# Moving the next tile's scores behind the transposes and the value products in each attention step

## The chip, the cores and the metric

The kernel runs on one core of a Trainium2 chip (trn2). The metric is device microseconds (us) of one launch. The engines are TensorE (PE; its weight loads are PEld), VectorE (DVE), ScalarE (ACT), GpSimd (POOL) and SyncE (SP, which issues most DMAs). Each engine works through its own queue in the order of the code; the queues meet at semaphores.

## The reference, cut to what matters

A two-layer encoder trunk over 1024 tokens of width 1024, in float32:

```python
for layer in range(2):
    h = rmsnorm(x, attn_norm[layer])
    x = x + (even_mixer(h, ...) if layer % 2 == 0 else mla_mixer(h, ...))
    h = rmsnorm(x, ffn_norm[layer])
    x = x + swiglu(h, w_gate[layer], w_up[layer], w_down[layer])
return rmsnorm(x, final_norm)

# even_mixer: 8 heads of dilated windows (all keys, with a mask in the bias) and
#             8 heads of a two-dimensional neighbourhood (512 or 768 keys a tile)
# mla_mixer:  16 heads over all 1024 keys, low-rank q and kv, rotary part
# both, per head and per 128 queries:
s = q @ k.T + bias;  p = softmax(s);  o = p @ v
```

## The kernel before, in words

**Tiles, pairs and steps.** Both attentions are cut into 128 tiles (TILES): 16 heads, 8 query blocks of 128 each. Two heads make a pair of 16 steps (NSTEP), so each attention has 8 pairs (PAIRS). Pairs 0 to 3 of the even attention are the dilated heads (here A), with 1024 keys a tile; pairs 4 to 7 (B) have 512 or 768 keys. The second layer's attention (C) has 1024 keys in all pairs. Below, a tile or a step has its number inside its pair: S(4) are the scores of tile 4 of this pair, T(1) the transposes of tile 1.

**The life of a tile x.** 1. Scores S(x) on PE (`scores`, L760) into one of two PSUM buffers psS; they wait until DVE has read S(x-2). 2. Bias, minimum and copy to SBUF on DVE (`bias_scores`, L1306), which wait for the scores and for T(x-3). 3. The exponential with its sum on ACT (`exp_scores`, L1066). 4. Reciprocal on DVE (L1314), normalising on POOL (`normalise`, L617). 5. Transposes T(x) on PE, one for each 128 keys, in two halves into the two banks psT (`turn_scores`, L773); they wait for the normalised tile and, half by half, until DVE has read the same bank of T(x-1). 6. The transposed tile is split in a rounded part (ACT, `keep_p_hi`, L1077) and the rest (DVE, `keep_p_lo`, L1322). 7. Every second step PE multiplies two tiles with the values, V(x,x+1) (`values`, L790). 8. ACT and DVE add the halves of that product (L1085, L1330) and SP stores it (`store_head`, L378).

**Values of a pair.** PE transposes them in two halves, in steps 2 and 3 (`turn_v`, L805, here tv0 and tv1). Of each half ACT takes the rounded part (`keep_v_hi`, L1100) and DVE the rest (`keep_v_lo`, L1336). The first value product of the pair, V(0,1) in step 4, waits for both halves, tv1 for DVE's part of the first.

**Fillers.** The projections for the next pair stand behind each step's other work on PE: in the even attention (`even_product`, L829 to L831) in steps 5 to 15 and in step 0 of the next pair, 12 matmuls each; in C (`c_product`, L954 to L956) in steps 5 to 9, 11, 13 and 15, 3 or 9 matmuls each. Steps 1 to 4 have no filler, and the last pair of each attention has none at all.

**Orders of the other engines.** In step t DVE works through: rest of a value half (steps 3, 4), bias of tile t, the filler's rest, rest of the transposes of tile t-2, sum of a value product, reciprocal of tile t, and in some steps of B the building of the next head's bias table (`build_b`, L1358 and L1360). ACT: the filler's rounded part or the copy of a value projection, rounded part of a value half (steps 3, 4), rounded part of the transposes of tile t-2, half of a value product (odd steps), exponential of tile t. POOL: normalises tile t, then splits weights.

**Last pair.** At step 6 of the last pair SP issues the loads of seven of the eight blocks of finished heads into hT (`early_heads`, L387). In C it waits for the scores of the next to last head to be done (`scored`), since their operands lie in hT. From step 8 on POOL splits four of these blocks in its order between the normalisings (L624, L626), the first of them once all seven have landed.

**The order on PE around the change** (even attention; C has the same with its own fillers and waits):

```python
for t in range(-1, TILES + 3):
    if t + 1 < TILES:
        ...                      # waits for the next pair's operands
        scores(0, t + 1, window_even, even_operands)
    if 2 <= t < TILES + 2:
        turn_scores(0, t - 2, window_even)
    if t >= 4 and t % 2 == 0:
        values(0, (t - 4) // 2, window_even)
    if step in (2, 3) and 0 <= pair < PAIRS:
        turn_v(0, pair, step - 2)
    if filler_even(t):
        even_product(*filler_even(t))
```

Of the kernel before, what the change touches and what calls it, by code (L numbers as in the profile page):

```python
# [33 lines left out]
TILES = PAIRS * NSTEP  # L34
# [95 lines left out]
def filler_even(t):  # L130

    pair, x = (t - 5) // NSTEP + 1, (t - 5) % NSTEP
    if t >= 5 and pair < PAIRS and x < 12:
        return pair, x // 2, x % 2
    return None
# [43 lines left out]
def landed_c(pair):  # L179

    return (12 * PAIRS + 12 * (pair - 1) + 8, 12 * PAIRS + 12 * (pair - 1)) if pair else (12 * PAIRS, 12 * PAIRS)


def free_c(pair, n):

    if pair == 0:
        return 16 * (12 * PAIRS + (4 if n == 5 else 0))
    return 16 * (landed_c(pair)[n not in FIRST_C]
                 + 4 * ((FIRST_C if n in FIRST_C else PLAIN_C[0:2] + (5,)).index(n)))
# [7 lines left out]
def blocks(ap):  # L197
    return ap.rearrange("p (b c) -> p b c", c=P)


def build(nc, x, t5, gains, w_even, rpb, w_even_out, w_odd, w_uq, w_uk, w_uv, w_odd_out, w_gate, w_up,
          w_down, eye, flip, onehot, cos, sin, mask_b, out):
    ctx = ExitStack()
    with ctx:
# [31 lines left out]
        def score(t):  # L236

            return xT[:, t % NSB * SEQ:(t % NSB + 1) * SEQ]
# [453 lines left out]
        def _(pe):  # L692
# [57 lines left out]
            def scores(t0, t, window, operands):  # L750

                k0, nk, _ = window(t)
                if t >= 2:
                    pe.wait_ge(S["biased"], t0 + t - 1)
                q0 = t % QB * P
                ops = operands(t // QB)
                for c in range(0, nk, HALF):
                    w = min(HALF, nk - c)
                    for n, (q, k) in enumerate(ops):
                        mm = pe.matmul(psS[t % 2][:, c:c + w], q[:, q0:q0 + P], k[:, k0 + c:k0 + c + w],  # L760
                                       start=n == 0, stop=n == len(ops) - 1)
                mm.then_inc(S["scored"], 1)

            def turn_scores(t0, t, window):

                nt = window(t)[1] // P
                cut = (nt + 1) // 2
                pe.wait_ge(S["normed"], t0 + t + 1)
                for b, (j0, j1) in enumerate(((0, cut), (cut, nt))):
                    if t:  # L770
                        pe.wait_ge(S["p_lo"], 2 * (t0 + t - 1) + b + 1)
                    for j in range(j0, j1):
                        mm = pe.transpose(psT[b][:, (j - j0) * P:(j - j0 + 1) * P], score(t)[:, j * P:(j + 1) * P],  # L773
                                          flip_t[:, :])
                    mm.then_inc(S["turned"], 1)

            def values(t0, g, window):

                k0, nk, _ = window(2 * g)
                pe.wait_ge(S["p_lo"], 2 * t0 + 4 * g + 4)  # L780
                if g:
                    pe.wait_ge(S["o_sum"], t0 // 2 + g)
                if g % 8 == 0:
                    pe.wait_ge(S["v_lo"], (t0 + 2 * g) // 8 + 2)
                a, b = 2 * g % 3, (2 * g + 1) % 3
                units = slice(a, a + 2) if b == a + 1 else slice(a, None, -2)
                n = 0
                for j in range(nk // P):
                    for s in range(2):
                        mm = pe.matmul(blocks(ps_o[:, 0:256]), vv[:, k0 // P + j, g // 4 % 2, :],  # L790
                                       PT[:, s, j, units, :], start=n == 0, stop=n == 2 * nk // P - 1)
                        n += 1
                mm.then_inc(S["pv"], 1)

            def turn_v(t0, pair, h):

                n = t0 // 8 + 2 * pair + h
                pe.wait_ge(S["v_row"], n + 1)
                if h:
                    pe.wait_ge(S["v_lo"], n)  # L800
                elif pair:
                    pe.wait_ge(S["v_row"], n + 2)
                for j in range(4):
                    o = h * HALF + j * P
                    mm = pe.transpose(ps_p[:, j * P:(j + 1) * P], row[:, o:o + P], eye_t[:, :])  # L805
                mm.then_inc(S["v_turn"], 1)

            def even_product(pair, n, part):

                c, h = n // 2, n % 2  # L810
                if part == 0:
                    pe.wait_ge(S["ws"], at("even", "ws", 2 * (3 * pair + c) + 2))
                    if pair:
                        if n == 0:
                            pe.wait_ge(S["v_lo"], 2 * pair)
                        elif n < 5:
                            pe.wait_ge(S["ev_lo"], 4 * pair + n)
                        else:
                            pe.wait_ge(S["v_row"], 2 * pair + 1)
                    elif n < 4:  # L820
                        pe.wait_ge(S["tc"], at("load", "tc", 6))
                    else:
                        pe.wait_ge(S["sr"], at("norm_a0", "sr", 2))
                o, hi, lo = even_bank(pair, n), even_w(pair, c, 0), even_w(pair, c, 1)
                for k in range(4 * part, 4 * part + 4):
                    if pair == 0 and c == 0:
                        pe.wait_ge(S["nl"], at("norm_a0", "nl", KT * h + k + 1))
                    w = slice(k * P, (k + 1) * P)
                    pe.matmul(o, hi[:, w], h_of(0, k, h), start=k == 0, stop=False)  # L829
                    pe.matmul(o, hi[:, w], h_of(1, k, h), start=False, stop=False)  # L830
                    mm = pe.matmul(o, lo[:, w], h_of(0, k, h), start=False, stop=k == KT - 1)  # L831
                if part:
                    mm.then_inc(S["prod"], 1)
# [7 lines left out]
                even_product(0, n, 1)  # L841
            for t in range(-1, TILES + 3):
                pair, step = t // NSTEP, t % NSTEP
                if t + 1 < TILES:
                    nxt = (t + 1) // NSTEP
                    if (t + 1) % NSTEP == 0:
                        pe.wait_ge(S["ev0"], 16 * 12 * (nxt + 1))
                        pe.wait_ge(S["ev1"], 16 * (12 * nxt + 8))
                    elif t == 0:
                        pe.wait_ge(S["ev_lo"], 4)  # L850
                        pe.wait_ge(S["v_row"], 2)
                    elif (t + 1) % NSTEP == 4:
                        pe.wait_ge(S["ev1"], 16 * 12 * (nxt + 1))
                    scores(0, t + 1, window_even, even_operands)
                if 2 <= t < TILES + 2:
                    turn_scores(0, t - 2, window_even)
                if t >= 4 and t % 2 == 0:
                    values(0, (t - 4) // 2, window_even)
                if step in (2, 3) and 0 <= pair < PAIRS:
                    turn_v(0, pair, step - 2)  # L860
                if filler_even(t):
                    even_product(*filler_even(t))
# [101 lines left out]
                c_product(0, n)  # L964
            for t in range(-1, TILES + 3):
                pair, step = t // NSTEP, t % NSTEP
                if t + 1 < TILES:
                    nxt = (t + 1) // NSTEP
                    if (t + 1) % NSTEP == 0:
                        if t < 0:  # L970
                            pe.wait_ge(S["kr_in"], 160)
                            pe.wait_ge(S["ev2"], 16 * 16)
                            pe.wait_ge(S["ev0"], free_c(0, 5))
                        else:
                            pe.wait_ge(S["ev0"], 16 * landed_c(nxt + 1)[0])
                            pe.wait_ge(S["ev1"], 16 * (landed_c(nxt)[1] + 8))
                    elif t == 0:
                        pe.wait_ge(S["ev_lo"], left_c(0, 5))
                    elif t == 3:
                        pe.wait_ge(S["ev0"], 16 * landed_c(1)[0])  # L980
                    elif (t + 1) % NSTEP == 4:
                        pe.wait_ge(S["ev1"], 16 * landed_c(nxt + 1)[1])
                    scores(TILES, t + 1, window_c, c_operands)
                if 2 <= t < TILES + 2:
                    turn_scores(TILES, t - 2, window_c)
                if t >= 4 and t % 2 == 0:
                    values(TILES, (t - 4) // 2, window_c)
                if step in (2, 3) and 0 <= pair < PAIRS:
                    turn_v(TILES, pair, step - 2)
                if filler_c(t):  # L990
                    c_product(*filler_c(t))
# [564 lines left out]
```

## Time and profile before

| | |
|---|---|
| median of 3 runs | 3047.58 us (3047.16 to 3048.37) |
| the profiled execution's own time | 3047.05 us, span of its trace 3045.3 us |
| PE busy | 2851.3 us, 94% of the span |
| DVE / ACT / POOL busy | 1411.2 / 924.7 / 1019.2 us |
| mean granted TensorE clock | 0.976 of full speed |
| even attention, first scores to last value product | about 81 to 671 us of the span |
| C, first scores to last value product | about 1656 to 2173 us of the span |

Times are microseconds from the start of the span. A row's busy time contains the pipeline of its matmuls, so what a group costs PE is read from its start to the start of the next group. The idle time in brackets on a row is that of the engine before the row, with what ended it.

### The profile page before, as it was taken

What the parts mean: (1) busy time and instruction counts of PE and PEld (TensorE: products, weight loads), DVE (VectorE), ACT (ScalarE), POOL (GpSimd) and SP (SyncE); (2) the same over time, 40 slices, a digit from 0 to 9 for tenths busy, and PEclk for the clock granted to TensorE, in tenths of its full rate; (3) what the DMA queues carried; (4) which work ended last, traced back from release to release, by engine and by line L of the source; (5) the groups of instructions that cost most, each with busy time, mean ns of one, the idle gap of its engine ahead of it and who ended that gap; (6) DMA issues with size and microseconds to landing.
All of it is one profiled execution on the core that took longest, in us unless ns stands there. A gap on an engine that the chain in (4) does not pass through costs nothing.

```text
span 3045.3 us, 38582 instructions
## 1 busy us (share of the span) xinstructions
PE 2851.3 (94%) x14044; PEld 2352.5 (77%) x14044; DVE 1411.2 (46%) x2277; ACT 924.7 (30%) x1686; POOL 1019.2 (33%) x782
## 2 busy tenths in 40 slices
PE   7899999969899999999994999999799999999997
PEld 4788887758588888888763888888676888888885
DVE  5556655561433323233345777777515323233324
ACT  3455544450200010000123666666402010000012
POOL 2333333344332333332321333343442333332332
PEclk9999999989899999999997999999899999999999
DMA  4433334332111111111123344332411111111111
GB/s 134 119 88 96 78 91 95 71 115 74 35 49 48 41 55 48 48 48 48 48 71 91 87 101 112 87 95 76 152 41 42 41 55 48 48 48 48 41 55 62
DMA packets 227320, 215.78 MB, mean 71 GB/s; under 512 B 41721, under 2 KB 187505, under 8 KB 226513
## 3 DMA queue, kind: packets, MB, share of 16 engines
q1 hardware_dynamic: 225543, 200.30, 23.9%
q10 hardware_dynamic: 1667, 14.07, 1.2%
q8 instruction: 62, 1.02, 0.1%
q14 instruction: 48, 0.39, 0.0%
HBM read 145.64 MB, written 17.04 MB: 53 GB/s over the span
## 4 chain that ended last, share of the span: by engine, by line
PE 84%; DVE 6%; ACT 3%; issue 3%; DMA 2%; SPq 1%; POOL 1%; ACTq 0%; DVEq 0%; POOLq 0%
PE psS L703 13%; PE psS L704 13%; PE psS L705 13%; PE psS L760 7%; PE psD L790 7%; PE psD L773 5%; PE psD L899 5%; PE psD L901 5%; PE psD L897 5%; PE psD L829 2%; PE psD L830 2%; PE psD L831 2%; DVE psD L1267 1%; DVE rstd L1262 1%; ACT xT L1066 1%
## 5 line engine op out<-in xcount | busy, mean ns | idle before, releaser
L703 PE MATMUL psS<-hT,W 128*128 128x512 f32 x1376 | 540.0, 392 | 28.8 <-POOL W L576 22.0
L704 PE MATMUL psS<-hT,W 128*128 128x512 f32 x1376 | 536.8, 390 | 0.0
L705 PE MATMUL psS<-hT,W 128*128 128x512 f32 x1376 | 536.5, 390 | 0.0
L617 POOL TENSOR_SCALAR xT<-xT,rden 128x1024 f32<-128x1024 f32 (+2 forms) x256 | 281.2, 1099 | 716.1 <-DVE rden L1314 716.1
L574 POOL CAST W<-stage 128x1024 fp32r<-128x1024 f32 x108 | 111.8, 1035 | 946.1 <-PE psS L705 531.0
L1406 DVE TENSOR_TENSOR row<-psS,row 128x512 f32<-128x512 f32 x88 | 60.8, 691 | 740.0 <-PE psS L705 740.0
L1322 DVE TENSOR_TENSOR pt<-psD,pt 128x512 fp32r<-128x512 f32 (+2 forms) x512 | 303.9, 635 | 201.6 <-ACT pt L1077 201.1
L1077 ACT ACTIVATE pt<-psD 128x512 fp32r<-128x512 f32 (+2 forms) x512 | 258.0, 556 | 266.9 <-PE psD L773 266.1
L703 PEld LDWEIGHTS psS<-hT,W 128*128 128x128 f32 x1376 | 259.1, 188 | 89.7 <-issue 25.9
L1416 DVE TENSOR_TENSOR xT<-psD,xT 128x512 f32<-128x512 f32 x352 | 237.4, 687 | 170.1 <-PE psD L901 170.0
L705 PEld LDWEIGHTS psS<-hT,W 128*128 128x128 f32 x1376 | 259.2, 188 | 54.2
L704 PEld LDWEIGHTS psS<-hT,W 128*128 128x128 f32 x1376 | 259.2, 188 | 53.9 <-issue 0.7
L1306 DVE CUSTOM_DVE_ANT_0 xT<-psS,xT 128x1024 f32<-128x1024 f32 (+2 forms) x256 | 287.4, 1123 | 2.4 <-PE psS L760 1.9
L1066 ACT ACTIVATE xT<-xT,mneg 128x1024 f32<-128x1024 f32 (+2 forms) x256 | 273.3, 1068 | 35.7 <-DVE mneg L1306 35.7
L790 PE MATMUL psD<-pt,vv 128*128 128x256 f32 x1856 | 254.8, 289 | 22.0 <-DVE vv L1336 18.4
L773 PE MATMUL psD<-flip_t,xT 128*128 128x128 f32 x1856 | 248.7, 275 | 14.8 <-POOL xT L617 9.9
L576 POOL TENSOR_TENSOR W<-stage,W 128x1024 fp32r<-128x1024 f32 x108 | 258.6, 2394 | 8.7
L773 PEld LDWEIGHTS psD<-flip_t,xT 128*128 128x128 f32 x1856 | 216.8, 141 | 50.2 <-POOL xT L617 13.3
L790 PEld LDWEIGHTS psD<-pt,vv 128*128 128x128 f32 x1856 | 231.4, 192 | 27.4 <-issue 23.2
L760 PE MATMUL psS<-kq 128*128 128x512 f32 x736 | 199.3, 396 | 31.9 <-DMA hT<-split_x 17.4
L1166 ACT ACTIVATE pt<-row 128x512 fp32r<-128x512 f32 x88 | 55.6, 632 | 454.7 <-DVE row L1406 454.7
L1162 ACT ACT_TABLE_LOAD x22 | 28.2, 1283 | 518.2 <-PE psS L705 518.2
(156 smaller groups left out, 4567.8 us busy)
## 6 DMA issues: line engine op xcount, KB each, us to landing
stage<-in_w_gate SPq DMA_DIRECT2D x44, 512.0 KB, 3.8
stage<-in_w_up SPq DMA_DIRECT2D x44, 512.0 KB, 3.8
stage<-in_w_down SPq DMA_DIRECT2D x44, 512.0 KB, 3.6
kq<-split_x SPq DMA_DIRECT2D x130, 128.0 KB, 2.4
kq<-row SPq DMA_DIRECT2D x126, 128.0 KB, 2.4
xT<-rel_c SPq DMA_DIRECT2D x16, 960.0 KB, 5.6
stage<-in_w_even SPq DMA_DIRECT2D x24, 512.0 KB, 4.0
heads<-o_out SPq DMA_DIRECT2D x128, 64.0 KB, 2.1
```

The lines of the kernel that those rows point to most:

```text
L576: pool.tensor_tensor(lo, src, hi.bitcast(F32), ALU.subtract).then_inc(S["ws"], 1)
L617: pool.tensor_scalar(s, s, rden[:, t % 4:t % 4 + 1], 1.0, ALU.mult, ALU.mult).then_inc(S["normed"], 1)
L703: pe.matmul(o, wop(0, k), rhs(0, k, h), start=n == 0, stop=False)
L704: pe.matmul(o, wop(0, k), rhs(1, k, h), start=False, stop=False)
L705: mm = pe.matmul(o, wop(1, k), rhs(0, k, h), start=False, stop=n == len(ks) - 1)
L760: mm = pe.matmul(psS[t % 2][:, c:c + w], q[:, q0:q0 + P], k[:, k0 + c:k0 + c + w], start=n == 0, stop=n == len(ops) - 1)
L773: mm = pe.transpose(psT[b][:, (j - j0) * P:(j - j0 + 1) * P], score(t)[:, j * P:(j + 1) * P], flip_t[:, :])
L790: mm = pe.matmul(blocks(ps_o[:, 0:256]), vv[:, k0 // P + j, g // 4 % 2, :], PT[:, s, j, units, :], start=n == 0, stop=n == 2 * nk // P - 1)
L1066: sc.activation(s, s, ACT.Exp, bias=mneg[:, t % 4:t % 4 + 1], scale=-1.0, accum_out=den[:, t % 4:t % 4 + 1]).then_inc(S["exped"], 1)
L1077: sc.activation(PT[:, 0, j0:j1, t % 3, :], blocks(psT[b][:, 0:(j1 - j0) * P]), ACT.Copy)\
L1306: ve.tensor_tensor_reduce(score(t)[:, 0:nk], psS[t % 2][:, 0:nk], table(h)[:, off:off + nk], -1.0, BIG, ALU.add, ALU.min, mneg[:, t % 4:t ...
L1322: ve.tensor_tensor(PT[:, 1, j0:j1, t % 3, :], blocks(psT[b][:, 0:(j1 - j0) * P]), PT[:, 0, j0:j1, t % 3, :].bitcast(F32), ALU.subtract).th ...
```

## The change

The call of `scores` with the waits ahead of it moves from the front of the step to behind `turn_scores` and `values`, in the even attention and in C. A step is S(t+1), T(t-2), V, value transposes, filler before, and T(t-2), V, S(t+1), value transposes, filler after. Nothing else is touched; the same instructions are issued, with the same waits.

```diff
             for t in range(-1, TILES + 3):
                 pair, step = t // NSTEP, t % NSTEP
+                if 2 <= t < TILES + 2:
+                    turn_scores(0, t - 2, window_even)
+                if t >= 4 and t % 2 == 0:
+                    values(0, (t - 4) // 2, window_even)
                 if t + 1 < TILES:
                     nxt = (t + 1) // NSTEP
...
                     scores(0, t + 1, window_even, even_operands)
-                if 2 <= t < TILES + 2:
-                    turn_scores(0, t - 2, window_even)
-                if t >= 4 and t % 2 == 0:
-                    values(0, (t - 4) // 2, window_even)
                 if step in (2, 3) and 0 <= pair < PAIRS:
                     turn_v(0, pair, step - 2)
                 if filler_even(t):
...
             for t in range(-1, TILES + 3):
                 pair, step = t // NSTEP, t % NSTEP
+                if 2 <= t < TILES + 2:
+                    turn_scores(TILES, t - 2, window_c)
+                if t >= 4 and t % 2 == 0:
+                    values(TILES, (t - 4) // 2, window_c)
                 if t + 1 < TILES:
                     nxt = (t + 1) // NSTEP
...
                     scores(TILES, t + 1, window_c, c_operands)
-                if 2 <= t < TILES + 2:
-                    turn_scores(TILES, t - 2, window_c)
-                if t >= 4 and t % 2 == 0:
-                    values(TILES, (t - 4) // 2, window_c)
```

## Rows read from the trace of the kernel before

**Rows 1.** The page's chain of waits: shares of the span by engine.
```profile
PE 84%; DVE 6%; ACT 3%; issue 3%; DMA 2%; SPq 1%; POOL 1%; ACTq 0%; DVEq 0%; POOLq 0%
```
**Rows 2.** Waits of PE: line, waited for: us in total, times, longest.
```profile
PE psD L790 <- DVE vv L1336: 18.4, 15, 2.6
...
PE psD L773 <- POOL xT L617: 9.9, 6, 7.2
...
PE psS L760 <- DVE mneg L1306: 4.7, 12, 0.9
...
PE psD L829 <- DVE split_x L1347: 1.7, 3, 0.6
```
**Rows 3.** Windows in pairs 5, 6 (B): length, busy PE to POOL, clock, DMA.
```profile
489.00:493.00 4.00, 3.63 (x23) 3.27 (x24) 3.84 (x10) 2.56 (x6) 3.51 (x5) 1.00 0.24 73
...
558.00:561.00 3.00, 2.55 (x13) 2.28 (x14) 2.84 (x7) 1.03 (x2) 2.59 (x4) 0.73 0.86 215
561.00:564.00 3.00, 3.00 (x13) 2.60 (x12) 2.04 (x7) 2.28 (x5) 2.29 (x3) 0.70 0.23 52
```
**Rows 4.** Timeline of PE, an A pair, steps 4 and 5.
```profile
177.67 1.21 PE L760 MATMUL psS<-kq 128*128 128x512 f32 x4 [0.42 <-DVE mneg L1306]
...
180.53 2.15 PE L790 MATMUL psD<-pt,vv 128*128 128x256 f32 x16 [0.77 <-DVE vv L1336]
182.51 1.09 PE L760 MATMUL psS<-kq 128*128 128x512 f32 x4
183.44 1.03 PE L773 MATMUL psD<-flip_t,xT 128*128 128x128 f32 x8
```
**Rows 5.** Timeline of DVE and ACT in the same A pair.
```profile
176.39 1.21 DVE L1306 CUSTOM_DVE_ANT_0 xT<-psS,xT 128x1024 f32<-128x1024 f32 x1
...
177.52 0.38 ACT L1085 ACTIVATE o_lo<-psD 64x256 f32<-64x256 f32 x1
...
177.80 1.14 ACT L1066 ACTIVATE xT<-xT,mneg 128x1024 f32<-128x1024 f32 x1
...
179.69 0.69 DVE L1336 TENSOR_TENSOR vv<-psD,vv 128x512 fp32r<-128x512 f32 x1 [0.46 <-ACT vv L1100]
```
**Rows 6.** Timeline of a B pair (pair 4): PE and ACT.
```profile
407.62 0.85 PE L760 MATMUL psS<-kq 128*128 128x512 f32 x4
408.31 1.04 PE L773 MATMUL psD<-flip_t,xT 128*128 128x128 f32 x8
...
416.24 0.94 ACT L1066 ACTIVATE xT<-xT,mneg 128x768 f32<-128x768 f32 x1 [0.18 <-DVE mneg L1306]
...
420.34 1.19 PE L790 MATMUL psD<-pt,vv 128*128 128x256 f32 x8 [2.45 <-DVE vv L1336]
```
**Rows 7.** Timeline of a C pair (pair 1): DVE, ACT, PE.
```profile
1731.80 1.21 DVE L1306 CUSTOM_DVE_ANT_0 xT<-psS,xT 128x1024 f32<-128x1024 f32 x1
...
1732.57 1.09 ACT L1077 ACTIVATE pt<-psD 128x512 fp32r<-128x512 f32 x2 [1.41 <-PE psD L773]
...
1733.96 1.14 ACT L1066 ACTIVATE xT<-xT,mneg 128x1024 f32<-128x1024 f32 x1
...
1736.68 2.15 PE L790 MATMUL psD<-pt,vv 128*128 128x256 f32 x16 [1.08 <-DVE vv L1336]
...
1738.67 1.56 PE L760 MATMUL psS<-hT 128*128 128x512 f32 x6
...
1740.06 1.04 PE L773 MATMUL psD<-flip_t,xT 128*128 128x128 f32 x8
```
**Rows 8.** Timeline of C's last pair: PE, SP's DMA queue, POOL.
```profile
2124.53 2.14 PE L790 MATMUL psD<-pt,vv 128*128 128x256 f32 x16 [0.78 <-DVE vv L1336]
...
2131.49 3.96 SPq L387 DMA_DIRECT2D hT<-heads  x7
...
2143.40 1.04 POOL L624 CAST hT<-hT 128x1024 fp32r<-128x1024 f32 x1 [1.60 <-DMA hT<-heads]
...
2166.63 1.09 PE L773 MATMUL psD<-flip_t,xT 128*128 128x128 f32 x8 [0.82 <-POOL xT L617]
```

## Prediction

> **What bounds the kernel now.** I read the chain of waits first: 84% of it is PE [rows 1], so a change pays or costs only where PE waits, or where its own work grows. Then PE's waits, where the reader is to see how little there is inside the two attentions: V(0,1) waits for DVE's rest of the values 15 times, 18.4 us, nearly once per pair (16 pairs); the transposes wait 9.9 us for POOL, 7.2 of it at one place; the scores wait 4.7 us for DVE; the largest wait of a filler is 1.7 us in three pieces [rows 2]. So the steps with fillers are PE at work, back to back, and the steps 1 to 4 of each pair, which have none, are where the engines behind PE set the pace. The timelines of these steps show what ends each wait: first an A pair [rows 4, 5], then B [rows 6], C [rows 7] and the end of C [rows 8].
>
> **What the change does to the order.** It adds and removes no instruction, so the busy time stays; only waits can change. Without the fillers S,T,V,S,T,V is the same circle as T,V,S, entered elsewhere. What changes is which piece stands between two events. By tv0 (step 2) both orders have issued the same work: S(3), T(0), V and everything before. From tv0 to the first filler (step 5) PE does
>
> before: S(4) T(1) tv1 S(5) T(2) V(0,1) S(6) T(3)
> after: T(1) S(4) tv1 T(2) V(0,1) S(5) T(3) S(6)
>
> Before, S(5) is done while V(0,1) still has to wait; after, it stands behind V(0,1) in PE's queue and can't fill that wait. Behind V(0,1) PE has S, T to do before, and S, T, S after. So **the filler comes later by one S, less whatever V(0,1) gains**. V(0,1) gains only if DVE's rest of the second value half comes earlier. Its chain is: tv0, the first half's ACT and DVE parts, the bias of tile 3 behind them on DVE, the exponential of tile 3, the second half's ACT part behind that on ACT, its DVE part. The new order helps it at one point: T(1) now precedes S(4), so that ACT has the transposes of tile 1 off its queue sooner and starts the exponential of tile 3 right behind the bias.
>
> **The sum, pair by pair.**
> *A, pairs 1 to 3.* S costs 183.44 - 182.51 = 0.93 us [rows 4]. The bias ends at 176.39 + 1.21 = 177.60, and the exponential starts at 177.80, behind the half of a value product of 177.52 [rows 5]. At most 0.2 can be won, some 0.1 of it is the handing over; I take 0.15. V(0,1) follows the DVE part (179.69 + 0.69 = 180.38) at 180.53. Loss 0.93 - 0.15 = 0.8, three times: 2.4 us. The wait of S(5) for the bias (0.42 at 177.67) goes away, but wins nothing, as V(0,1) held PE up behind it anyway.
> *B, pairs 4 to 6.* S with 768 keys is four matmuls, 408.31 - 407.62 = 0.69 us. The exponential starts at 416.24 having waited for the bias, so nothing can be won in front of it, and V(0,1) stays at 420.34 with its wait [rows 6]. Loss 0.69, three times: 2.1 us.
> *C, pairs 1 to 6.* S is 1740.06 - 1738.67 = 1.39 us. The bias ends at 1731.80 + 1.21 = 1733.01 and the exponential starts at 1733.96, because ACT got the transposes of tile 1 only at 1732.57 (they were behind S(4)) [rows 7]. Up to 0.95 can be won; less the handing over, 0.85. Loss 1.39 - 0.85 = 0.54, six times: 3.2 us. Other C pairs may win less: from 0.3 to 1.39 each.
> *The two pairs 0.* V(0,1) is held up in the same way; with nothing won 0.9 in A. In C from 0.54 to 1.39; I take 0.9, near the middle. Together 1.8 us.
> *Last pair of the even attention.* Nothing. The transposes wait 7.2 us for POOL there [rows 2], since POOL stands in its queue until seven blocks of heads have landed. Their loads wait for V(0,1) of that pair to be stored, which stays where it was, so the loss falls into this wait. Without that cover it would be another 0.7.
> *Last pair of C.* Here a load depends on the moved scores. SP issued the seven loads at 2131.49 [rows 8]; they need S(7), which stood ahead of T(4) and V. Now, from V(0,1) on, PE does V, S(5), T(3), S(6), T(4), V, S(7). With V 1.98 (180.53 to 182.51 [rows 4]), S 1.39 and T about 0.8 (T stands between S and V, eight transposes), that is 2 x 1.98 + 3 x 1.39 + 2 x 0.8 = 9.7 us. V(0,1) began at 2124.53; I let it begin 0.6 earlier. S(7) ends at 2133.6, and the loads go out 2.1 us later. POOL waited 1.60 us for them already (to 2143.40), and at the other end T(15) waits for POOL (2166.63, 0.82) [rows 8]; so POOL's queue carries the delay through. 2.1 us, with bounds 0 (POOL catches up in its gaps) and 2.8 (T and V, behind which S(7) moved).
>
> 2.4 + 2.1 + 3.2 + 1.8 + 0 + 2.1 = 11.6 us. Against the profiled execution's 3047.05 us (0.5 below the median of 3047.58) this gives **3058.6 us**, 0.4% more. The lower ends (0.7 x 3, 0.5 x 3, 0.3 x 6, 1.2, 0, 0) make 6.6, the upper ones (0.93 x 4, 0.69 x 4, 1.39 x 7, 2.8) 19: 3053.7 to 3066.
>
> What hides the rest: in steps with fillers both orders keep S and T together between two fillers, so that the eviction of a filler's bank has the same cover; T(x) still has V, S and a filler between it and T(x-1); and S finds its PSUM buffer free earlier than before. Start-up waits for loads are ahead of all this.
>
> **The clock.** The B pairs' V(0,1) ends a wait of 2.6 us; S(5) in front of it shortened it. In pair 6 the granted clock behind that wait was 0.73 and 0.70 over two stretches of 3 us (partly the 1.2 GHz level), in pair 5 it stayed at 1.00 [rows 3]. A fall therefore cost 3 x 0.27 + 3 x 0.30 = 1.7 us. The Trainium skill ("TensorE: Matmul & The Clock Gate", section "HAM oscillation — how this bites in real kernels") warns of idle gaps between bursts of matmuls, as the clock falls in them; the trace agrees in one of two like pairs. By that rule the longer gaps of this change would cost more than the sum says; by the row of pair 5 nothing. The sum has none of it; it is the third rival.
>
> **Rivals.** *1, faster.* T ahead of S lets ACT start sooner by a whole S, and V(0,1) gains more than S costs. It decides where the gain passes 0.93 (A), 0.69 (B) or 1.39 us (C). The most that it could give is all of V(0,1)'s waits, 18.4 us less the 2.5 or so of the last even pair, 16 us: 3031. With 0.5 us beyond that point in 14 pairs it is 7 us: 3040. For it: ACT's wait for T(1) in C (1.41, [rows 7]). Against: the bias, held by the value half, starts the exponential, and leaves 0.15, 0 and 0.85 to be won. 12%.
> *2, no difference to measure.* C's pairs come out even (the gain there as long as S), and POOL's gaps take the delay at the end: 2.4 + 2.1 + 0.9 = 5.4, 3052.5. For it: 0.85 is within 0.54 of S in C. 22%, with all else within 6 us of before.
> *3, slower by more.* The clock falls behind V(0,1) in the other two of the B pairs 4 to 6 and in the gap before POOL's release in C's last pair: 3 x 1.7 = 5.1 on top, 3063.7; with C's pairs winning nothing (another 5) 3069. 14%.
> My forecast has the remaining 52%.
>
> **Range and chances.** A change within 0.2%, 6.1 us, can't be told from none. Faster 0.12 is rival 1, same 0.22 rival 2, slower 0.66 the forecast and rival 3. The range reaches down to the edge of rival 1 and up to most of rival 3: 3046 to 3067. The likeliest case's own range is 3053.7 to 3066.
>
> **What would show it.** Right: PE's wait of V(0,1) for DVE's rest of the values grows from 18.4 to some 25 to 32 us, and S's wait of 4.7 us for DVE goes; in A the time from V(0,1) to the first filler is longer by 0.93; the exponential of tile 3 starts right behind the bias in C; the steps with fillers keep their length; the loads of heads in C come about 2 us later and T waits for POOL there for some 4 us. Wrong: if V(0,1) comes earlier by as much as S, if fillers or S begin to wait in steps 5 to 15, or if new waits appear on T for DVE beyond about 1.5 us a pair.

## The result, and the profile after

| | before | after |
|---|---|---|
| median | 3047.16 us of 5 runs (3042.11 to 3048.37) | 3061.91 us of 5 runs (3059.95 to 3063.73) |
| profiled execution, span | 3047.05, 3045.3 us | 3061.42, 3059.6 us |
| mean granted TensorE clock | 0.976 | 0.971 |

The ratio (time after over time before) is 1.0051, with a 95% interval of 1.0037 to 1.0066; the changed kernel is slower, by 14.75 us between the medians. Forecast were 3058.6 us, 11.6 more than before, and a range of 3046 to 3067.

The page of the kernel after, busy time of each engine and the chain of waits by engine [rows 1 for before]:

```profile
PE 2856.5 (93%) x14044; PEld 2358.3 (77%) x14044; DVE 1407.5 (46%) x2277; ACT 920.2 (30%) x1686; POOL 1020.7 (33%) x782
...
PE 85%; DVE 6%; issue 3%; ACT 3%; DMA 2%; SPq 1%; POOL 1%; DVEq 0%; ACTq 0%; POOLq 0%
```

The same 14044 matmuls; PE is still the chain, and busy for 5.2 us longer (2851.3 before). No added instruction explains that; below, some of them run at a lower clock.

PE's waits after (us in total, times, longest); [rows 2] has those of before:

```profile
PE psD L790 <- DVE vv L1336: 21.1, 16, 2.8
...
PE psD L773 <- DVE pt L1322: 16.1, 28, 1.1
PE psD L773 <- POOL xT L617: 13.2, 7, 6.5
```

One of them was not among the rows of before. There it reads:

```profile
PE psD L773 <- DVE pt L1322: 4.5, 10, 1.5
```

The wait of the scores (4.7) is gone. V(0,1) waits 2.7 us more, the transposes 11.6 us more for DVE's rest of the tile ahead (`pt`) and 3.3 more for POOL.

Where the time went, stretch by stretch. A pair is taken from its first value transposes (tv0) to those of the next, in the profiled executions; the last pair to its last value product.

| stretch | before, us | after, us | longer by |
|---|---|---|---|
| start of the span to tv0 of pair 0 | 93.58 | 91.55 | -2.0 |
| A pairs 0 to 3 | 80.77, 80.00, 80.00, 79.03 | 80.86, 80.63, 80.67, 81.17 | 0.1, 0.6, 0.7, 2.1 |
| B pairs 4 to 6 | 68.36, 69.10, 70.63 | 70.47, 70.73, 71.58 | 2.1, 1.6, 1.0 |
| last even pair | 48.35 | 48.51 | 0.2 |
| C pair 0 | 64.90 | 65.73 | 0.8 |
| C pairs 1 to 6 | 64.96 to 64.57, sum 388.13 | 65.20 to 65.22, sum 391.26 | 3.1 |
| last pair of C | 51.86 | 55.62 | 3.8 |

The two attentions take 17.2 us more (9.4 and 7.8, from their first scores to their last value product). The start gave some of it back by chance: in twelve profiled executions of this study it took from 90.9 to 94.6 us, with nothing to tell the orders apart.

**An A pair after** (start, length, engine; to be held against [rows 4, 5]):

```profile
174.28 1.21 DVE L1306 CUSTOM_DVE_ANT_0 xT<-psS,xT 128x1024 f32<-128x1024 f32 x1
...
175.54 1.15 ACT L1066 ACTIVATE xT<-xT,mneg 128x1024 f32<-128x1024 f32 x1 [0.50 <-DVE mneg L1306]
...
176.25 1.16 PE L773 MATMUL psD<-flip_t,xT 128*128 128x128 f32 x8 [1.00 <-DVE pt L1322]
...
178.27 2.14 PE L790 MATMUL psD<-pt,vv 128*128 128x256 f32 x16 [0.86 <-DVE vv L1336]
...
180.25 1.09 PE L760 MATMUL psS<-kq 128*128 128x512 f32 x4
...
181.18 1.03 PE L773 MATMUL psD<-flip_t,xT 128*128 128x128 f32 x8
...
181.97 1.17 PE L760 MATMUL psS<-kq 128*128 128x512 f32 x4
```

From the end of tile 3's bias (174.28 + 1.21 = 175.49) to V(0,1) it is 2.78 us; before, 177.60 to 180.53, it was 2.93: 0.15 won, as the prediction had it. Behind V(0,1) stand S, T and S, one S (0.93) more than before. V's wait stayed near its 0.77, because T(2), now at the front of the step, has a wait of its own (1.00) that was covered by S(5).

**A C pair after** (pair 1; before: [rows 7]):

```profile
1737.41 1.21 DVE L1306 CUSTOM_DVE_ANT_0 xT<-psS,xT 128x1024 f32<-128x1024 f32 x1
...
1738.67 1.15 ACT L1066 ACTIVATE xT<-xT,mneg 128x1024 f32<-128x1024 f32 x1 [0.23 <-DVE mneg L1306]
...
1739.38 1.16 PE L773 MATMUL psD<-flip_t,xT 128*128 128x128 f32 x8 [0.56 <-DVE pt L1322]
...
1741.40 2.15 PE L790 MATMUL psD<-pt,vv 128*128 128x256 f32 x16 [0.86 <-DVE vv L1336]
1743.39 1.55 PE L760 MATMUL psS<-hT 128*128 128x512 f32 x6
```

The exponential starts 0.05 behind the bias (1738.62), where before it came 0.95 behind. From the bias to V(0,1) it is 2.78 us, before 1733.01 to 1736.68, or 3.67: 0.89 won, 0.85 foretold.

**A B pair** (pair 5: tv0, ACT's part of it and V(0,1), first before, then after):

```profile
481.74 0.60 PE L805 MATMUL psD<-eye_t,row 128*128 128x128 f32 x4
...
481.98 0.94 ACT L1066 ACTIVATE xT<-xT,mneg 128x768 f32<-128x768 f32 x1 [0.47 <-DVE mneg L1306]
...
482.91 0.57 ACT L1100 ACTIVATE vv<-psD 128x512 fp32r<-128x512 f32 x1
...
489.37 1.19 PE L790 MATMUL psD<-pt,vv 128*128 128x256 f32 x8 [2.60 <-DVE vv L1336]
```

```profile
485.35 0.60 PE L805 MATMUL psD<-eye_t,row 128*128 128x128 f32 x4
...
485.99 0.60 ACT L1100 ACTIVATE vv<-psD 128x512 fp32r<-128x512 f32 x1
...
492.32 1.24 PE L790 MATMUL psD<-pt,vv 128*128 128x256 f32 x8 [2.81 <-DVE vv L1336]
```

V(0,1) began 7.63 us behind tv0 before, and 6.97 after: 0.66 earlier. Before, ACT took its part of the first value half only behind the exponential of tile 2 (481.98), 1.17 us behind tv0; after, that exponential is out of its way, and it is 0.64. In pair 6 V(0,1) began 7.61 us behind tv0 before and 6.97 after. Only in pair 4, the one of [rows 6], it is 6.97 in both.

**The clock** (windows of pair 3 after; length, busy PE to POOL, granted clock, DMA):

```profile
337.00:340.00 3.00, 1.59 (x10) 1.30 (x11) 2.66 (x6) 2.66 (x5) 1.91 (x3) 0.95 0.42 123
340.00:343.00 3.00, 3.00 (x16) 3.00 (x15) 1.93 (x5) 1.24 (x2) 2.33 (x3) 0.50 0.24 74
```

and PE in the same stretch:

```profile
337.55 1.16 PE L773 MATMUL psD<-flip_t,xT 128*128 128x128 f32 x8 [1.00 <-DVE pt L1322]
...
339.57 3.63 PE L790 MATMUL psD<-pt,vv 128*128 128x256 f32 x16 [0.86 <-DVE vv L1336]
343.00 1.16 PE L760 MATMUL psS<-kq 128*128 128x512 f32 x4
```

V(0,1) took 3.43 us to the next scores, in place of 1.98: it ran at 0.50, the level of 1.2 GHz. By the granted clock of the trace such stretches stand at or behind V(0,1) of pairs 3 to 7 after; before, behind that of pair 6 alone (pairs 5 and 6 are in [rows 3]).

**The last pair of C after** (PE, SP's queue, POOL; before: [rows 8]):

```profile
2132.66 2.14 PE L790 MATMUL psD<-pt,vv 128*128 128x256 f32 x16 [0.86 <-DVE vv L1336]
...
2142.75 3.32 SPq L387 DMA_DIRECT2D hT<-heads  x7
...
2154.66 1.04 POOL L624 CAST hT<-hT 128x1024 fp32r<-128x1024 f32 x1 [4.72 <-DMA hT<-heads]
...
2159.29 1.97 PE L773 MATMUL psD<-flip_t,xT 128*128 128x128 f32 x8 [3.65 <-POOL xT L617]
...
2179.28 1.09 PE L773 MATMUL psD<-flip_t,xT 128*128 128x128 f32 x8 [0.30 <-POOL xT L617]
```

The loads go out 10.09 us behind V(0,1), 6.96 before; POOL's first cast waits 3.1 us longer for them, PE 3.65 us for POOL. The transposes behind this gap took 1.97 in place of 1.09, at the lower clock, and from the cast to T(15) it is 24.62 us in place of 23.23.

### The profile page after: what moved, and what is told of

It is laid out like the page before. It is cut to its first block, busy times and chain, and to the rows that moved or that the text cites. A ratio compares the mean times of both kernels' runs of the same rounds, so it can differ in the third digit from the quotient of the medians.

```text
span 3059.6 us, 38582 instructions
## 1 busy us (share of the span) xinstructions
PE 2856.5 (93%) x14044; PEld 2358.3 (77%) x14044; DVE 1407.5 (46%) x2277; ACT 920.2 (30%) x1686; POOL 1020.7 (33%) x782
## 4 chain that ended last, share of the span: by engine, by line
PE 85%; DVE 6%; issue 3%; ACT 3%; DMA 2%; SPq 1%; POOL 1%; DVEq 0%; ACTq 0%; POOLq 0%
PE psS L703 13%; PE psS L704 13%; PE psS L705 13%; PE psS L760 7%; PE psD L790 7%; PE psD L773 5%; PE psD L897 5%; PE psD L901 5%; PE psD L899 5%; PE psD L829 3%; PE psD L831 3%; PE psD L830 3%; DVE psD L1267 1%; DVE rstd L1262 1%; PE psD L724 1%
## 5 line engine op out<-in xcount | busy, mean ns | idle before, releaser
L790 PE MATMUL psD<-pt,vv 128*128 128x256 f32 x1856 | 259.1, 293 | 24.7 <-DVE vv L1336 21.1
L773 PE MATMUL psD<-flip_t,xT 128*128 128x128 f32 x1856 | 253.7, 278 | 29.5 <-DVE pt L1322 16.1
L760 PE MATMUL psS<-kq 128*128 128x512 f32 x736 | 208.0, 409 | 26.3 <-DMA hT<-split_x 16.7
```

## The experiments

The kernels of a group ran beside their own runs of the kernel before, whose median stands with each group. "Old" and "new" are the two orders of a step.

### Each attention by itself, and two tests of the theory (before: 3046.57 us)

`e1_even_only` has the new order in the even attention alone, `e2_c_only` in C alone.

> The new order in the even attention only, the old one in C. Theory (S stands behind the first value product of a pair and can't fill its wait; TensorE's clock falls behind the longer wait): about +9 us of the change's whole, with half-speed stretches behind the first value product of the pairs 3 to 7, so 3055 to 3058. Rival (the loss sits at the end of C and in its shorter lead from scores to transposes): no more than +4 us, 3051.

Measured: 3058.59 us, ratio 1.0035 (1.0020 to 1.0049), just over the range expected and far from the rival's 3051. C took 514.3 us from first scores to last value product (before 514.2). The clock fell behind V(0,1) in six pairs of the even attention, the pairs 0 and 1 among them (82.25 and 82.08 us); in pair 3, where it was expected, it did not.

> The new order in C only. Theory: 0.5 to 0.6 us in each C pair, 0.8 in the first, nearly 4 at the end of the last, together +8 us, 3055. The two halves add up to the whole change. Rival: C carries most of the loss, +11 us or more.

Measured: 3055.44 us, ratio 1.0028 (1.0017 to 1.0040). C pairs 65.88, then 65.19 to 65.22, last pair 55.86; the even attention as before (587.3 against 588.8). The halves make 12.0 and 8.9 us, together more than the whole change's 14.75; their intervals (6 to 15 and 5 to 12 us) hold it. So the loss lies in both attentions, and in the profiled runs the order in one leaves the time of the other as it was.

`e3_step4_scores_first` has the new order except in step 4, where S(5) fills the wait of V(0,1) again:

```diff
+                if step != 4 and 2 <= t < TILES + 2:
+                    turn_scores(0, t - 2, window_even)
...
                     scores(0, t + 1, window_even, even_operands)
-                if 2 <= t < TILES + 2:
+                if not (step != 4) and 2 <= t < TILES + 2:
                     turn_scores(0, t - 2, window_even)
```

(against the kernel before; the value products likewise, and C in the same way)

> The changed kernel in both attentions, but in step 4 of each pair, the step of the first value product, the scores stand first again (S(5), T(2), V(0,1)). Theory: S(5) fills the wait again, no fall of the clock in the pairs 3 to 5, even attention as before; in C the first value product still comes 0.85 us earlier than before, so each C pair is shorter than before by 0.5 to 0.9; the loads of the last pair go out less than 1 us late. 3040 to 3047, not slower than the kernel before. Rival (the shorter way from scores to transposes makes the transposes wait for VectorE, whatever the place of one product): all steps but one in sixteen have the new order, so 3057 to 3061, with the transposes' wait for VectorE still near 16 us.

Measured: 3041.92 us, ratio 0.9985 (0.9976 to 0.9995): under the kernel before. A pairs 79.87, 79.82, 79.85, 78.64 us; C pairs 63.95 to 63.97 from pair 1 on. PE's wait for the values:

```profile
PE psD L790 <- DVE vv L1344: 13.5, 15, 2.5
...
PE psD L773 <- DVE pt L1330: 7.1, 17, 1.1
```

With one step of 16 put back, V(0,1) waits less than before (18.4), and T's wait for DVE has shrunk from 16.1 (4.5 before). The rival, that T waits for DVE in all steps, would have left the time near 3060; it is refuted. Two numbers of the expectation missed. The clock still fell in the pairs 4 to 6 (70.33, 69.78, 70.38 us), though S(5) stood ahead of V(0,1) there. And the loads of C's last pair went out 14.80 us behind its tv0, 1.2 later than before (13.58), not less than 1: S(7) still stood behind T(4) and V(2,3) in step 6, which the expectation forgot. That pair took 56.61 us; from the loads' issue to POOL's first cast it was 0.8 longer than before, and the clock fell in the gap behind it (25.97 us from the cast to T(15), 23.23 before).

`e4_fill_b_wait` is the changed kernel; in step 4 of the B pairs PE computes S(5) three times more, between T(2) and V(0,1), each result overwritten by the next:

```diff
+                if step == 4 and 4 <= pair < PAIRS:
+                    pe.wait_ge(S["biased"], t)
+                    for _ in range(3):
+                        scores(0, t + 1, window_even, even_operands, False)
                 if t >= 4 and t % 2 == 0:
                     values(0, (t - 4) // 2, window_even)
```

> The changed kernel with three extra copies of the scores of tile 5 ahead of the first value product in the B pairs (4 to 7), written to the buffer that the real ones overwrite; they fill the wait of 2.8 us and delay nothing. Theory with the clock: no fall of the granted clock behind that wait in the pairs 4 to 6, each pair shorter by 1.3 to 1.6 us than in the changed kernel, 4 to 5 us in all, 3057, while the 0.7 us of S per pair stays lost. Rival (the 2 us of a B pair are waits of the engines, the clock only follows): pairs as long as in the changed kernel, 70.5 us, and 3062.

Measured: 3054.34 us, ratio 1.0025 (1.0016 to 1.0035), less than the 3057 expected, with 48 matmuls more than the changed kernel. PE in pair 4:

```profile
420.29 0.85 PE L774 MATMUL psD<-flip_t,xT 128*128 128x128 f32 x6 [0.58 <-DVE pt L1327]
420.89 2.33 PE L760 MATMUL psS<-kq 128*128 128x512 f32 x12
423.95 1.18 PE L791 MATMUL psD<-pt,vv 128*128 128x256 f32 x8 [0.72 <-DVE vv L1341]
```

and the granted clock around it:

```profile
422.00:426.00 4.00, 3.28 (x24) 2.89 (x23) 3.80 (x9) 1.29 (x3) 3.63 (x3) 1.00 0.29 86
```

The changed kernel has 0.94 and then 0.50 in such a stretch (419 to 425). The pairs 4 to 6 took 69.02, 69.00 and 69.00 us in place of 70.47, 70.73 and 71.58, with V(0,1) beginning 6.97 to 6.98 us behind tv0 as in the changed kernel; so the falls cost 1.45, 1.73 and 2.58 us there. Without them pair 4 loses 69.02 - 68.37 = 0.65 us, against 0.69 foretold. The pairs 5 and 6 lose nothing: in the old order and without a fall, pair 5 took 69.10 us (before) and pair 6 69.07 (e6).

### The end of C, the gain, and a better order (before: 3045.78 us)

`e5_c_last_pair_old` is the changed kernel with the last pair of C old.

> The changed kernel, with only the last pair of C back in the order of before. Theory (the seven loads of heads wait for S(7), which the change put behind T(4) and a value product, and POOL's queue carries the delay to the end of the pair): from tv0 of C's last pair to its last value product 51.9 us, as before (changed kernel 55.6); the loads go out 56.9 us behind tv0's order point as before, not 60.8; pairs 0 to 6 of C keep 65.2 to 65.7 us each; time 3061.9 - 3.8 = 3058.1 us, 3057 to 3059. Rival (the last pair is longer because of the value product behind its wait and the clock's fall in the gap, not because of the loads): the last pair keeps 54 us or more, time 3060 to 3062.

Measured: 3057.93 us, ratio 1.0043 (1.0030 to 1.0057); last pair 51.92 us, its loads 6.97 behind V(0,1):

```profile
2133.69 2.15 PE L790 MATMUL psD<-pt,vv 128*128 128x256 f32 x16 [0.79 <-DVE vv L1344]
...
2140.66 3.74 SPq L387 DMA_DIRECT2D hT<-heads  x7
...
2157.30 1.09 PE L773 MATMUL psD<-flip_t,xT 128*128 128x128 f32 x8 [0.46 <-POOL xT L617]
```

So the 3.8 us are the order inside this pair. (The expectation's 56.9 and 60.8 us aren't found from a tv0 in the traces: from tv0 of pair 6 to the loads it is 78.2 us before, 81.2 in the changed kernel and 78.8 here.) Whether the loads or V(0,1) with S(5) behind it made them, this run can't tell; e10 below does.

`e6_t1_first_in_c` is the kernel before, with step 3 of C's pairs alone new: T(1) ahead of S(4), nothing else.

```diff
+                if step == 3 and 2 <= t < TILES + 2:
+                    turn_scores(TILES, t - 2, window_c)
...
                     scores(TILES, t + 1, window_c, c_operands)
-                if 2 <= t < TILES + 2:
+                if not (step == 3) and 2 <= t < TILES + 2:
                     turn_scores(TILES, t - 2, window_c)
```

> The kernel before, and in C, in step 3 of each pair alone, T(1) ahead of S(4). Theory (what the change wins is the earlier start of the exponential of tile 3 in this one step, less its handing over; all else of it costs): the pairs 1 to 6 of C 63.9 to 64.1 us in place of 64.6 to 65.0, the last pair 0.5 to 0.8 shorter than 51.9, the loads of heads not later; time 3047 - 5 = 3042 us, 3041 to 3043. Rival 1 (the gain of the run with step 4 alone in the old order came from the steps with fillers): pairs of C at 64.6, time 3046 to 3048. Rival 2 (the prediction's worst bound for C: nothing is won by T(1) ahead of S(4)): as rival 1.

Measured: 3042.60 us, ratio 0.9991 (0.9982 to 1.0000). C pairs 64.03 to 64.32 from pair 1 on, last pair 51.34; C in all 510.3 us against 514.2. Pair 1 of C:

```profile
1731.53 1.22 DVE L1310 CUSTOM_DVE_ANT_0 xT<-psS,xT 128x1024 f32<-128x1024 f32 x1
...
1732.78 1.15 ACT L1070 ACTIVATE xT<-xT,mneg 128x1024 f32<-128x1024 f32 x1 [0.38 <-DVE mneg L1310]
...
1735.52 2.14 PE L790 MATMUL psD<-pt,vv 128*128 128x256 f32 x16 [0.19 <-DVE vv L1340]
```

From the bias to V(0,1) it is 2.77 us, as in the changed kernel: what the change wins in C behind the bias is this one exchange. The even attention is that of before, yet its B pairs took 69.88, 70.69 and 69.07 us, with a fall of the clock in two of them: the old order has the falls too, now and then.

`e7_best_b_old` takes the exchange where it won: new except in step 4 in the A pairs and in C; B pairs old; the last pair of C old but for its step 3.

> New order except in step 4, and only where it won: the A pairs of the even attention, and C without its last pair (of which step 3 alone is new); B pairs as before. Theory: A pairs 79.9, 79.8, 79.9, 78.6 us, B pairs 68.4 to 70.6 with the clock's falls as they come, C pairs 64.0, last pair of C 51.2: even 1.6 less than before, C 5.5 less; 3047 - 7 = 3040 us, 3038.5 to 3042. Rival (the order in the steps with fillers matters to the pair's length, so that pairs that mix orders lose again): 3044 to 3048.

Measured: 3039.41 us, ratio 0.9979 (0.9970 to 0.9988). A pairs 80.21, 79.80, 79.80, 78.64, C pairs 63.91 to 63.98 from pair 1 on, last pair 51.92 (0.7 more than expected), B pairs with two falls (70.00, 69.04, 70.63).

`e8_best_b_fill` has B new except in step 4 as well, and there S(5) is computed three times ahead of T(2):

```diff
+                    if step == 4 and 4 <= pair < PAIRS:
+                        for _ in range(2):
+                            scores(0, t + 1, window_even, even_operands, False)
                     scores(0, t + 1, window_even, even_operands)
```

> As the kernel with the new order except in step 4, its last C pair old but for step 3, and in step 4 of the B pairs PE computes S(5) three times (24 matmuls more in all; the two extra results are overwritten), so that it is busy ahead of V(0,1). Theory (the clock falls behind the wait of 2.5 us of V(0,1), each fall costing 1.4 to 1.7 us; filled, it does not fall): B pairs 68.6 to 69.0 us each, clock 1.00 behind V(0,1), V's wait in B under 1.5; time 3039 us, 3037.5 to 3041, some 2 us under the run without fill and with the last C pair old. Rival (extra work on PE delays T(2) and with it DVE and ACT, as much as the clock gives back): B pairs 70 us, time 3041 to 3043.

Measured: **3034.92 us, ratio 0.9966 (0.9954 to 0.9979)**, the best of the study: 10.9 us under the kernel before of the same group, and under the range expected, with 32 matmuls more (the expectation's 24 miscounts). B pairs 68.83, 68.78, 68.77. PE in pair 4:

```profile
412.71 2.38 PE L760 MATMUL psS<-kq 128*128 128x512 f32 x12 [0.16 <-DVE mneg L1318]
414.93 0.82 PE L774 MATMUL psD<-flip_t,xT 128*128 128x128 f32 x6
416.79 1.19 PE L791 MATMUL psD<-pt,vv 128*128 128x256 f32 x8 [1.04 <-DVE vv L1348]
```

The clock was 1.00 from 408 to 424 us. One stretch was worse than in the run before it: C's last pair, the same code as there, took 54.45 us, since POOL's first cast came 13.5 us behind the loads' issue (12.5 there, 11.9 in the kernel before), and PE's clock fell in the gap:

```profile
2134.18 1.88 PE L774 MATMUL psD<-flip_t,xT 128*128 128x128 f32 x8 [2.03 <-POOL xT L617]
```

Of the 2.5 us more than in e7, 1.0 is the later cast and 1.5 the way from there to T(15) (24.78 us, 23.25 in e7). Why POOL could start only later stays open.

### The loss alone, and the loads alone (before: 3046.54 us)

`e9_step4_alone` is the kernel before with step 4 alone new: the loss without the gain.

> The kernel before, with the new order in step 4 of every pair alone: S(5) behind T(2) and V(0,1), all other steps old. Theory (the loss of the change is the one S that stood in the wait of V(0,1); the gain is T(1) ahead of S(4) in step 3, which this run lacks): it loses more than the whole change. A pairs 1 to 3 80.8, 80.8, 79.9 us (before 80.0, 80.0, 79.0), C pairs 1 to 6 65.9 (1.25 to 1.39 over 64.6; the whole change has 65.2), B pairs 69.1 to 71.7 as the clock falls; the last pair of C 53.3, as S(7) comes later by one S of 1.39 only. Time 3047 + 10.5 in C + 6 in the even attention = 3062 to 3065 us. Rival (the loss comes from the steps with fillers, where S now stands behind T and V): C pairs 64.6 to 65.0, time under 3055.

Measured: 3075.41 us, ratio 1.0096 (1.0081 to 1.0112). Where the clock held, the pairs came nearly as expected: A 80.87 and 79.94, C 65.94 three times (pairs 2, 5 and 6). Against the same pairs of the kernel before, S(5) behind V(0,1) costs 0.87 and 0.91 us in A and 1.2 to 1.35 in C, with the steps with fillers all in the old order; pair 4 of C, 66.22, lost 1.65 with the clock held, which was not followed. The total missed by over 10 us, since longer waits let the clock fall in more places: A pairs of 82.51 and 82.24, C pairs of 67.65 and 67.30, and V(0,1) of C's last pair (55.70 in place of 53.3). V(0,1) of pair 1 of C, with the two waits ahead of it:

```profile
1745.86 1.16 PE L773 MATMUL psD<-flip_t,xT 128*128 128x128 f32 x8 [0.97 <-DVE pt L1330]
...
1748.51 3.59 PE L790 MATMUL psD<-pt,vv 128*128 128x256 f32 x16 [1.49 <-DVE vv L1344]
```

`e10_c_last_step6_old` is the changed kernel with step 6 of C's last pair alone old, so that S(7) stands ahead of T(4) and V(2,3):

> The changed kernel, with step 6 of C's last pair alone in the old order, so that S(7), for which the loads of heads wait, stands ahead of T(4) and V(2,3) again; its step 4 stays new. Theory (the loads wait for S(7)): the loads are issued 2.8 us (T and V, 0.8 + 1.98) earlier than in the changed kernel, 58 us in place of 60.8 behind the last tv0 of pair 6, and the last pair takes 52.8 to 53.3 us in place of 55.6; time 3059 us, 3057.5 to 3060. Rival (the length of the pair comes from V(0,1) and S(5) behind its wait, and the loads are covered): 55 us or more, time 3061 to 3062.

Measured: 3056.39 us, ratio 1.0032 (1.0021 to 1.0043); last pair 52.00 us, both a little under the expected ranges.

```profile
2131.96 2.15 PE L790 MATMUL psD<-pt,vv 128*128 128x256 f32 x16 [0.86 <-DVE vv L1344]
...
2139.19 3.30 SPq L387 DMA_DIRECT2D hT<-heads  x7
...
2156.41 1.09 PE L773 MATMUL psD<-flip_t,xT 128*128 128x128 f32 x8 [1.46 <-POOL xT L617]
```

The loads go out 7.23 us behind V(0,1), 2.86 earlier than in the changed kernel (2.8 expected). V(0,1) with S(5) behind it is as in the changed kernel, so the loads made the loss. That the pair won 3.6 us, not 2.8, is the clock: PE waits 1.46 us for POOL instead of 3.65, its transposes take 1.09, and from POOL's first cast to T(15) it is 23.21 us in place of 24.62. That is 2.86 + 1.41, less 0.64, as the cast came 12.55 us behind the loads' issue, and 11.91 in the changed kernel.

## Why the prediction was right, and where its sum was short

**The mechanism was right.** "The filler comes later by one S, less whatever V(0,1) gains" holds on both sides: the loss alone (e9) is 0.9 in A and 1.2 to 1.65 in C, against 0.93 and 1.39; the gain alone, from the bias to V(0,1) in pair 1, is 0.15 in A (rows above) and, in e6, 0.90 in C, against 0.15 and 0.85. That the steps with fillers keep their length is borne out by e3, which has nearly all of them new and is faster than before.

The rule also holds pair by pair, within 0.15 us, when V(0,1) is counted from tv0 in the profiled runs before and after:

| pairs | V(0,1) earlier behind tv0, us | S less that | longer, without falls |
|---|---|---|---|
| A 0; 1 to 3 | 0.89; 0.30 | 0.04; 0.63 | 0.1; 0.63, 0.67, 0.49 |
| B 4; 5, 6 | 0.00; 0.66, 0.64 | 0.69; 0.03, 0.05 | 0.65; -0.10, -0.07 |
| C 0; 1; 2 to 6 | 0.58; 1.04; 0.77 | 0.81; 0.35; 0.62 | 0.8; 0.25; 0.48 to 0.63 |

(Pair 3 after is 79.52 us, the same code without a fall in e5; B after is that of e4, and pair 6 before that of e6.)

**One term of the sum was sized wrong: the B pairs.** The prediction read pair 4 and said that V(0,1) "stays at 420.34 with its wait", for all three. In the pairs 5 and 6 it came 0.65 earlier behind tv0, and this gain pays for the whole S. The new order helped V(0,1)'s chain there at its start, at tv0, and not only at the "one point" that the prediction named. Without falls B lost 0.5 us in all, 2.1 foretold.

The other terms: A pairs 1 to 3 1.8 us, 2.4 foretold, as V(0,1) gained 0.30 and not 0.15. C pairs 1 to 6 3.1, 3.2 foretold; pair 1, from which the 0.85 was read, is not like the others, but the sum comes out. The two pairs 0: 0.1 and 0.8, 0.9 each foretold; the A one was 0.8 in e5 (81.54), where V(0,1) gained 0.21 and not 0.89. Last even pair: 0.2, nothing foretold. Of the last pair of C, the loads' way was sized rightly: they came 2.4 us later behind tv0 (13.58 to 15.95), 2.1 foretold, and POOL's queue carried it to the end.

**The other step that failed is a term that was left out:** the clock, of which the prediction wrote "The sum has none of it; it is the third rival". It fell in pairs 3, 4, 5 and 6 and in C's last pair (and in pair 7, where the wait for POOL covers it). The falls cost 81.17 - 79.52 = 1.65 us in pair 3, 1.45, 1.73 and 2.58 in the pairs 4 to 6 and 24.62 - 23.23 = 1.39 in C's last pair, 8.8 us in all; the kernel before had one of them, of 1.6 (70.63 against the 69.07 of e6). That is 7.2 us more.

**That 11.6 us came so near to 14.75 is in part luck.** The order of the work alone made 8.9 us (1.9 in A, 0.5 in B, 0.2 in the last even pair, 3.9 in C's pairs 0 to 6, 2.4 in its last), not 11.6; the falls added 7.2, and the start of the profiled run hid 2.0. The rest of the 14.3 us between the two spans, 0.2, lies outside the stretches of the table. Rival 3 named most of the places, the other two B pairs and the gap before POOL's release, at 1.7 each, but not pair 3; with its 5.1 us it gave 3063.7. The measured 3061.91 lies between the two.

The rows could have told. [Rows 3] showed a fall in one of two like B pairs. By the granted clock of the twelve profiled runs, it fell at or behind V(0,1) of the pairs 4 to 6 in 15 of 15 with S(5) behind V(0,1) (after, e1, e5, e9, e10), in 9 of 15 with S(5) ahead (before, e2, e3, e6, e7), and in none of 6 where the wait is filled (e4, e8). In the A pairs it fell in 6 of 24 with S(5) behind V(0,1) (e4 now among these) and in none of 24 with S(5) ahead (e8 among these). The counts support that S(5) behind V(0,1) makes falls likelier; why e3, with S(5) ahead, had one in all three B pairs stays open.

The Trainium skill ("TensorE: Matmul & The Clock Gate", section "HAM oscillation — how this bites in real kernels") has PE's clock fall in idle gaps between bursts of matmuls. The counts agree with this direction.

**What was foretold of the profile.** Right: the wait of S goes; the exponential starts right behind the bias in C; from V(0,1) to the first filler it is 1.01 us longer in pair 1 (0.93 foretold); the loads come some 2 us later; T waits for POOL there some 4 us (3.65). Wrong: V(0,1)'s wait should have grown to 25 to 32 us and is 21.1. T(2) has become the first in its step, and part of what S(5) had filled is now T(2)'s wait for DVE (1.00 in A, 0.58 in B, 0.56 in C). The prediction gave 1.5 us a pair for that as the limit of its being wrong; the 11.6 us more are 0.7 a pair.

By the exchange of step 3 alone (e6), C's pairs 1 to 6 won 0.4 to 0.9 us, as V(0,1) came 0.89 us earlier behind tv0 in pair 1, 0.25 in pair 2 and 0.62 in the others.

## What to carry to other kernels

In an in-order queue, exchanging two pieces costs the piece that no longer fills a wait and wins what the other lets start sooner: follow both up to the next event that they share, in each group of like stages and not in one of them alone, and look whether the two can be had apart, as here in steps 3 and 4. Ask of every wait that a change lengthens on TensorE whether the clock falls behind it, and count the falls in several executions before a sum leaves them out. A DMA that waits for a moved piece can carry the delay through a queue far from it.

## What the runs showed of the hardware

- The granted clock fell behind short waits. In the gap of C's last pair the transposes behind POOL's release ran at full speed after waits of 0.44 (before), 1.07 (e7) and 1.46 us (e10), and at the lower level after 2.03 (e8), 3.65 (after) and 3.77 us (e2). The wait alone does not decide: in pair 3, with 1.00 and 0.86 us ahead of V(0,1) in PE's queue, it fell in the changed kernel and not in e5, of the same code there.
- Work that nothing reads paid for itself: 48 and 32 matmuls in waits of PE held the clock at 1.00 in the B pairs, and the pairs 4 to 6 were shorter by 1.5 to 2.6 us each (e4 against after) and by 1.0 to 1.6 (e8 against e3, the same code in B without the fill).
